# Routed expert blocks: hidden transposes between the two halves of the next block's gate|up products, outputs ahead of the hidden rounding

## The chip, the cores and the metric

The kernel runs on one core of a Trainium2 chip. The metric is the device time of one execution in microseconds, lower is better. TensorE's clock is granted at one of two levels, 1.2 or 2.4 GHz; the profile shows the granted clock as a share of the full one.

## The reference

Two transformer-like blocks run one after the other over 512 tokens of width 1024, in float32. The change lies in the mixture of experts that ends the first block: 64 experts, 8 of them for each token, each with gate, up and down weights.

```python
def expert_block(acc, blk):
    tok, wt, e = blk
    yb = swiglu(h_pad[tok], w_e_gate[e], w_e_up[e], w_e_down[e]) * wt[:, None]
    return acc.at[tok].add(yb), None
```

Here `swiglu(x, wg, wu, wd)` is `(silu(x @ wg) * (x @ wu)) @ wd`, with 1024 inputs, 256 hidden values and 1024 outputs. The rows of an expert are padded to blocks of 128. Before and behind this stage lie attention, gating and projection stages, and a second block with its own experts (PEER), which the change does not touch.

## The kernel before

The function `experts` does the mixture of experts. It works on blocks of 128 rows: T = 4 blocks of the shared expert (b = 0 to 3) and NR = 95 routed blocks (b = 4 to 98, NB = 99). The routed blocks are 64 "base" blocks, one for each expert, and 31 "over" blocks for rows beyond 128 of one expert, in the order base, base, over, ... Which expert an over block belongs to is known only at run time, so its weights come by indirect DMAs that POOL issues; those of base blocks come by plain DMAs of the SP queue.

Each block has three weight units of 1 MB (128 x 2048 float32): two halves of gate|up, and one for down. Every matmul is done in three passes of reduced precision. So ScalarE rounds a unit to `w_hi` (`high`, L1595, 1.9 us) and VectorE subtracts it to get `w_lo` (`low`, L1741, 2.3 us). The same is done for the gathered rows (`x_high` L1621, `x_low` L1759) and the hidden rows (`hidden_high` L1607, `hidden_low` L1753). Five slots hold gate|up units and two hold down units; a slot is refilled once TensorE's products have read it.

A block b goes through these steps. TensorE transposes its rows (`turn_x`, 8 transposes into `ps_x`, L1970) three blocks ahead. `gate_up(b)` makes 24 products of 512 columns, 12 for each half, into `ps_gu` (L1936 to L1938); each half waits for its own unit's `w_lo`. ScalarE applies silu (`silu`, L1601), VectorE multiplies by up into `hidden` (`multiply`, L1748). TensorE transposes `hidden` (`turn_hidden`, 2 transposes into `ps_h`, L1961). ScalarE and VectorE split it (`hidden_high`, `hidden_low`). `down(b)` makes 12 products into `ps_d`. ScalarE scales them with the rows' weights into `block_out` (`out`, two halves, L1615), and POOL adds them to DRAM with an indirect scatter-add (`put`, L1559). A scatter-add is issued only when the one before it has landed.

The order on each engine is written out by hand, and each engine works through its queue in that order. In iteration b of the loop over routed blocks:

- TensorE: `turn_hidden(b)`, both halves of `gate_up(b + 1)`, `turn_x(b + 3)`, `down(b)`. A `gate_up(T)` stands ahead of the loop.
- ScalarE: `hidden_high(b)`, `out(b - 1)`, two gate|up conversions, `silu(b + 1)`, `x_high(b + 3)`, one down conversion.
- VectorE: `hidden_low(b)`, two gate|up subtractions, `multiply(b + 1)`, `x_low(b + 3)`, one down subtraction.
- POOL: over loads of gate|up units that are free (L1542), the gathers of rows and block weights for b + 7 (L1527, L1531), an over load of a down unit, `put(b)`.

The conversions in iteration b are those of the gate|up units of block b + 2 and of the down unit of block b + 1.

Of the kernel before, what the change touches and what calls it, by code (L numbers as in the profile page):

```python
# [1288 lines left out]
NB = T + NR  # L1289
# [60 lines left out]
def experts(core, a, keep, scratch):  # L1350
# [25 lines left out]
    def slot(n):  # L1376
        w, part = units[n]
        return (2 * w + part) % RING_GU if part < 2 else RING_GU + w % RING_DN
# [101 lines left out]
    def w_of(b):  # L1480
        return 0 if b < T else b - T + 1
# [10 lines left out]
    with (core.psum("ps_x", [P, D], F32) as ps_x, core.psum("ps_gu", [P, 2, 2 * FF], F32) as ps_gu,  # L1492
# [99 lines left out]
        def _(act):  # L1592
            def high(n):
                arrived(act, n)
                nc.scalar.activation(w_hi[:, slot(n), :], w_raw[:, slot(n), :], ACT.Copy).then_inc(hi_done.sem, 1)  # L1595

            def silu(b):
                act.wait_ge(gu_mm.sem, 2 * b + 2)
                if b >= 2:
                    act.wait_ge(hid_done.sem, b - 1)  # L1600
                nc.scalar.activation(sg[:, b % 2, :], ps_gu[:, b % 2, 0:FF], ACT.Silu).then_inc(silu_done.sem, 1)  # L1601

            def hidden_high(b):
                act.wait_ge(h_turned.sem, b + 1)
                if b >= 2:
                    act.wait_ge(dn_mm.sem, 2 * (b - 1))
                nc.scalar.activation(h_hi[:, b % 2, :], ps_h[:, b % 2, 0:FF], ACT.Copy).then_inc(h_hi_done.sem, 1)  # L1607

            def out(b):
                if b >= NO:  # L1610
                    act.wait_ge(stored[b % NO].sem, 16 * (b // NO))
                for h in range(2):
                    act.wait_ge(dn_mm.sem, 2 * b + h + 1)
                    weight = 1.0 if b < T else wslot[:, at_row[b - T]:at_row[b - T] + 1]
                    nc.scalar.activation(ob[:, b % NO, h * S:(h + 1) * S], ps_d[:, h, :], ACT.Copy, scale=weight) \  # L1615
                        .then_inc(out_done.sem, 1)

            def x_high(b):
                act.wait_ge(x_turned.sem, b - T + 1)
                act.wait_ge(gu_mm.sem, 2 * (b - T) + 2)  # L1620
                nc.scalar.activation(x_hi[:, :, b % 4 * P:(b % 4 + 1) * P],  # L1621
                                     ps_x[:].rearrange("p (k t) -> p k t", k=KD), ACT.Copy).then_inc(xT_hi_done.sem, 1)
# [46 lines left out]
                x_high(b)  # L1669
            silu(T)  # L1670
            for b in range(T, NB):
                hidden_high(b)
                if b > T:
                    out(b - 1)
                ready = [n for n in range(3 * (b - T) + 8, 3 * (b - T) + 11) if n < len(units)]
                for n in ready:
                    if units[n][1] < 2:
                        high(n)
                if b + 1 < NB:
                    silu(b + 1)  # L1680
                if b + 3 < NB:
                    x_high(b + 3)
                for n in ready:
                    if units[n][1] == 2:
                        high(n)
# [248 lines left out]
        def _(pe):  # L1934
            def three(out, s_hi, s_lo, m_hi, m_lo, first, last):
                nc.tensor.matmul(out, s_hi, m_hi, start=first, stop=False)  # L1936
                nc.tensor.matmul(out, s_hi, m_lo, start=False, stop=False)  # L1937
                return nc.tensor.matmul(out, s_lo, m_hi, start=False, stop=last)  # L1938

            def gate_up(b, halves=(0, 1)):  # L1940
                at = slice(b % 4 * P, (b % 4 + 1) * P)
                if b >= T:
                    pe.wait_ge(xT_lo_done.sem, b - T + 1)
                if b >= 2:
                    pe.wait_ge(hid_done.sem, b - 1)
                for half in halves:
                    n = number[w_of(b), half]
                    s = slot(n)
                    pe.wait_ge(lo_done.sem, n + 1)
                    for j in range(4):  # L1950
                        k, cols = 4 * half + j, slice(j * 2 * FF, (j + 1) * 2 * FF)
                        last = three(ps_gu[:, b % 2, :], x_hi[:, k, at], (x_lo_all if b < T else x_lo)[:, k, at], w_hi[:, s, cols],
                                     w_lo[:, s, cols], k == 0, k == KD - 1)
                    last.then_inc(gu_mm.sem, 1)

            def turn_hidden(b):
                pe.wait_ge(hid_done.sem, b + 1)
                if b >= 2:
                    pe.wait_ge(h_lo_done.sem, b - 1)
                for j in range(2):  # L1960
                    last = nc.tensor.transpose(ps_h[:, b % 2, j * P:(j + 1) * P], hid[:, b % 2, j * P:(j + 1) * P],  # L1961
                                               ident[:])
                last.then_inc(h_turned.sem, 1)

            def turn_x(b):
                pe.wait_ge(x_in[b % 4].sem, 32 * ((b - T) // 4 + 1))
                if b > T:
                    pe.wait_ge(xT_lo_done.sem, b - T)
                for k in range(KD):
                    last = nc.tensor.transpose(ps_x[:, k * P:(k + 1) * P], xb[:, b % 4, k * P:(k + 1) * P], ident[:])  # L1970
                last.then_inc(x_turned.sem, 1)

            def down(b):
                n = number[w_of(b), 2]
                s = slot(n)
                pe.wait_ge(h_lo_done.sem, b + 1)
                pe.wait_ge(lo_done.sem, n + 1)
                for h in range(2):
                    if b >= 1:
                        pe.wait_ge(out_done.sem, 2 * b - 1 + h)  # L1980
                    for k in range(2):
                        cols, of = slice(k * D + h * S, k * D + (h + 1) * S), slice(k * P, (k + 1) * P)
                        last = three(ps_d[:, h, :], h_hi[:, b % 2, of], h_lo[:, b % 2, of], w_hi[:, s, cols],
                                     w_lo[:, s, cols], k == 0, k == 1)
                    last.then_inc(dn_mm.sem, 1)
# [55 lines left out]
                turn_x(b)  # L2041
            gate_up(T)
            for b in range(T, NB):
                turn_hidden(b)
                if b + 1 < NB:
                    gate_up(b + 1)
                if b + 3 < NB:
                    turn_x(b + 3)
                down(b)
# [986 lines left out]
```

## Time and profile before

| | us |
|---|---|
| Median of three runs | 4083.94 |
| Lowest and highest | 4059.62, 4099.17 |
| The profiled execution | 4067.6 |
| Its span in the trace | 4065.4 |

| Engine | busy us | share of the span |
|---|---|---|
| TensorE (PE) | 3760.4 | 92% |
| VectorE (DVE) | 2431.7 | 60% |
| ScalarE (ACT) | 1731.3 | 43% |
| GpSimd (POOL) | 675.0 | 17% |

The shares are means over all stages; what one stage is bound by is to be read in windows of its own. In rows of a timeline the first number is the start and the second the duration, in us, and the brackets at the end hold the time for which the engine stood idle before, and what ended it. PEld is the load of the weights of a matmul, which overlaps the matmuls. Each matmul is shown for longer than its place in the pipeline; their pace is read from the starts.

### The profile page before, as it was taken

How to read it: one execution, taken by the hardware profiler on the slowest of the kernel's cores; microseconds unless marked ns; L12 is line 12 of the kernel's file. 1: busy time of each engine (PE TensorE's matmuls, PEld its weight loads, DVE VectorE, ACT ScalarE, POOL GpSimd, SP SyncE). 2: the span in 40 equal slices, each digit the busy share in tenths (PEclk: the TensorE clock that was granted, in tenths of full speed). 3: DMA queues.
4: the chain of work that ended last, by engine and by line, in shares of the span. 5: the costliest groups of instructions: out<-in, count | busy, mean ns of one | idle time of the engine just before them, and what ended most of it. 6: DMA issues, size and time to landing. Idle time of an engine off the chain costs nothing. (4 is left out here: it accounts for less than half of the span.)

```text
span 4065.4 us, 47036 instructions
## 1 busy us (share of the span) xinstructions
PE 3760.4 (92%) x18652; PEld 3092.3 (76%) x18652; DVE 2431.7 (60%) x3754; ACT 1731.3 (43%) x1981; POOL 675.0 (17%) x390
## 2 busy tenths in 40 slices
PE   7999986699999999959879887999999999999999
PEld 5887865477877887847667676888888887888887
DVE  3563534678888888944375444997666634444444
ACT  3332512378888888842132223333333332222222
POOL 0002000166666777500000000000000000000000
PEclk9999978799999999979888898999999999999999
DMA  5452023277777777732121021444455555555554
GB/s 181 136 186 76 1 75 144 79 268 245 246 260 238 264 245 265 238 117 83 34 68 42 26 79 67 137 135 142 148 197 190 188 173 196 200 187 194 200 186 176
DMA packets 261385, 641.62 MB, mean 158 GB/s; under 512 B 49104, under 2 KB 162528, under 8 KB 218288
## 3 DMA queue, kind: packets, MB, share of 16 engines
q1 hardware_dynamic: 216800, 599.61, 42.2%
q0 software_dynamic: 44368, 39.01, 4.5%
q8 instruction: 149, 2.44, 0.2%
q14 instruction: 68, 0.56, 0.0%
HBM read 673.51 MB, written 125.33 MB: 196 GB/s over the span
## 5 line engine op out<-in xcount | busy, mean ns | idle before, releaser
L1741 DVE TENSOR_TENSOR w_lo<-w_raw,w_hi 128x2048 fp32r<-128x2048 f32 x288 | 652.9, 2290 | 120.1 <-ACT w_hi L1595 119.9
L1595 ACT ACTIVATE w_hi<-w_raw 128x2048 fp32r<-128x2048 f32 x288 | 543.5, 1919 | 60.7 <-DMA w_raw<-in_e_w,over_rows 57.1
L2690 DVE TENSOR_TENSOR w_lo<-w_raw,w_hi 128x2048 fp32r<-128x2048 f32 x128 | 293.2, 2291 | 350.5 <-ACT w_hi L2627 350.4
L2627 ACT ACTIVATE w_hi<-w_raw 128x2048 fp32r<-128x2048 f32 x128 | 245.3, 1916 | 527.9 <-DMA w_raw<-in_peer_u 281.7
L1283 PE MATMUL ps_peer<-peer_xT_hi,w_hi 128*128 128x512 f32 x1024 | 408.2, 399 | 4.0 <-DVE w_lo L2690 4.0
L1283 PE MATMUL ps_peer<-w_hi,coef_hi 128*128 128x512 f32 x1024 | 399.7, 390 | 4.4 <-DVE coef_lo L2787 4.4
L1284 PE MATMUL ps_peer<-w_lo,coef_hi 128*128 128x512 f32 x1024 | 399.4, 390 | 0.0
L1284 PE MATMUL ps_peer<-peer_xT_lo,w_hi 128*128 128x512 f32 x1024 | 399.3, 390 | 0.0
L1285 PE MATMUL ps_peer<-w_hi,coef_lo 128*128 128x512 f32 x1024 | 399.3, 390 | 0.0
L1285 PE MATMUL ps_peer<-peer_xT_hi,w_lo 128*128 128x512 f32 x1024 | 399.3, 390 | 0.0
L1936 PE MATMUL ps_gu<-w_hi,h2T_hi 128*128 128x512 f32 x792 | 321.7, 406 | 0.7 <-DVE w_lo L1741 0.7
L543 DVE TENSOR_TENSOR w_lo<-w,w_hi 128x1024 fp32r<-128x1024 f32 (+5 forms) x130 | 171.8, 1332 | 245.2 <-ACT w_hi L529 244.4
L1937 PE MATMUL ps_gu<-w_lo,h2T_hi 128*128 128x512 f32 x792 | 313.0, 395 | 0.0
L1938 PE MATMUL ps_gu<-w_hi,h2T_lo 128*128 128x512 f32 x760 | 300.5, 395 | 0.0
L529 ACT ACTIVATE w_hi<-w 128x1024 fp32r<-128x1024 f32 (+5 forms) x130 | 147.7, 1144 | 355.3 <-DMA w<-in_w_in 234.4
L1559 POOL DMA_INDIRECT expert_rows<-block_out,slot_token x95 | 206.5, 2173 | 129.4 <-DMA expert_rows<-block_out,slot_token 51.5
L1283 PEld LDWEIGHTS ps_peer<-w_hi,coef_hi 128*128 128x128 f32 x1024 | 192.9, 188 | 45.3 <-issue 4.8
L1283 PEld LDWEIGHTS ps_peer<-peer_xT_hi,w_hi 128*128 128x128 f32 x1024 | 192.9, 188 | 43.0 <-DVE w_lo L2690 5.2
L1284 PEld LDWEIGHTS ps_peer<-w_lo,coef_hi 128*128 128x128 f32 x1024 | 192.9, 188 | 40.1
L1285 PEld LDWEIGHTS ps_peer<-peer_xT_hi,w_lo 128*128 128x128 f32 x1024 | 192.5, 188 | 40.6
L1285 PEld LDWEIGHTS ps_peer<-w_hi,coef_lo 128*128 128x128 f32 x1024 | 192.9, 188 | 39.9
L1284 PEld LDWEIGHTS ps_peer<-peer_xT_lo,w_hi 128*128 128x128 f32 x1024 | 192.8, 188 | 37.8
(499 smaller groups left out, 7621.7 us busy)
## 6 DMA issues: line engine op xcount, KB each, us to landing
w_raw<-in_e_w SPq DMA_DIRECT2D x195, 1024.0 KB, 6.7
w_raw<-in_peer_u SPq DMA_DIRECT2D x64, 1024.0 KB, 5.9
w_raw<-in_peer_v SPq DMA_DIRECT2D x64, 1024.0 KB, 4.9
acts<-act_out SPq DMA_DIRECT2D x64, 512.0 KB, 6.5
gates<-gate_tile SPq DMA_DIRECT2D x8, 4096.0 KB, 15.3
act_back<-acts SPq DMA_DIRECT2D x64, 512.0 KB, 5.8
gates_back<-gates SPq DMA_DIRECT2D x64, 512.0 KB, 7.0
w<-in_w_in SPq DMA_DIRECT2D x60, 512.0 KB, 4.8
```

Of the source, the lines that this page charges most:

```text
L543: nc.vector.tensor_tensor(half_of(w_lo, b, half), half_of(w, b, half), half_of(w_hi, b, half).bitcast(F32), ALU.subtract) \
L1283: nc.tensor.matmul(out, w_hi, x_hi, start=first, stop=False)
L1284: nc.tensor.matmul(out, w_hi, x_lo, start=False, stop=False)
L1285: return nc.tensor.matmul(out, w_lo, x_hi, start=False, stop=last)
L1559: nc.gpsimd.indirect_dma_start(out=scratch["expert_rows"], out_offset=bass.IndirectOffsetOnAxis(ap=tok[:, r:r + 1], axis=0), in_=ob[:, b % ...
L1595: nc.scalar.activation(w_hi[:, slot(n), :], w_raw[:, slot(n), :], ACT.Copy).then_inc(hi_done.sem, 1)
L1741: nc.vector.tensor_tensor(w_lo[:, slot(n), :], w_raw[:, slot(n), :], w_hi[:, slot(n), :].bitcast(F32), ALU.subtract).then_inc(lo_done.sem, 1)
L1936: nc.tensor.matmul(out, s_hi, m_hi, start=first, stop=False)
L1937: nc.tensor.matmul(out, s_hi, m_lo, start=False, stop=False)
L1938: return nc.tensor.matmul(out, s_lo, m_hi, start=False, stop=last)
L2627: nc.scalar.activation(w_hi[:, n % 2, :], w[:, n % 2, :], ACT.Copy).then_inc(w_hi_done.sem, 1)
L2690: nc.vector.tensor_tensor(w_lo[:, n % 2, :], w[:, n % 2, :], w_hi[:, n % 2, :].bitcast(F32), ALU.subtract) \
```

## The change

In the loop over routed blocks, half 0 of `gate_up(b + 1)` moves ahead of `turn_hidden(b)` on TensorE, and half 1 stays behind it. On ScalarE `out(b - 1)` moves ahead of `hidden_high(b)`. Nothing else is changed, and each engine has the same instructions as before.

```diff
@@ ScalarE, in experts
             for b in range(T, NB):
-                hidden_high(b)
                 if b > T:
                     out(b - 1)
+                hidden_high(b)
@@ TensorE, in experts
             gate_up(T)
             for b in range(T, NB):
+                if b + 1 < NB:
+                    gate_up(b + 1, (0,))
                 turn_hidden(b)
                 if b + 1 < NB:
-                    gate_up(b + 1)
+                    gate_up(b + 1, (1,))
                 if b + 3 < NB:
                     turn_x(b + 3)
                 down(b)
```

## Rows read from the trace of the kernel before

**Rows 1.** Windows: start:end, length, then busy us and instructions of each engine, clock, DMA.

```profile
817.00:1736.42 919.42, 889.20 (x4308) 733.03 (x4309) 795.44 (x560) 776.74 (x746) 631.39 (x365) 0.99 0.77 253
```

**Rows 2.** Line L1961 on TensorE, 800 to 1740 us: durations, starts, idle time before.

```profile
L1961 PE MATMUL ps_h<-ident,hidden x190: 270/272/476, 817.0 to 1736.5; 128*128 128x128 f32 x190
...
  DVE hidden L1748: 31.2, 21
```

**Rows 3.** Timeline of TensorE: first hidden transposes, products, an undisturbed block.

```profile
817.00 0.45 PE L1961 MATMUL ps_h<-ident,hidden 128*128 128x128 f32 x2 [0.93 <-DVE hidden L1748]
...
1208.23 0.39 PE L1937 MATMUL ps_gu<-w_lo,h2T_hi 128*128 128x512 f32 x1
1208.46 0.39 PE L1938 MATMUL ps_gu<-w_hi,h2T_lo 128*128 128x512 f32 x1
...
1313.92 0.38 PE L1961 MATMUL ps_h<-ident,hidden 128*128 128x128 f32 x2
1319.60 1.04 PE L1970 MATMUL ps_x<-ident,x 128*128 128x128 f32 x8
1323.24 0.38 PE L1961 MATMUL ps_h<-ident,hidden 128*128 128x128 f32 x2
```

**Rows 4.** Timeline of ScalarE, then VectorE, in the block that starts at 1313.92.

```profile
1314.34 0.39 ACT L1607 ACTIVATE hidden_hi<-ps_h 128x256 fp32r<-128x256 f32 x1 [0.16 <-PE ps_h L1961]
1314.62 1.26 ACT L1615 ACTIVATE block_out<-ps_d,block_weights 128x512 f32<-128x512 f32 x2
1315.76 3.73 ACT L1595 ACTIVATE w_hi<-w_raw 128x2048 fp32r<-128x2048 f32 x2
...
1321.60 1.91 ACT L1595 ACTIVATE w_hi<-w_raw 128x2048 fp32r<-128x2048 f32 x1
...
1317.73 4.50 DVE L1741 TENSOR_TENSOR w_lo<-w_raw,w_hi 128x2048 fp32r<-128x2048 f32 x2 [0.88 <-ACT w_hi L1595]
1322.14 0.41 DVE L1748 TENSOR_TENSOR hidden<-silu_gate,ps_gu 128x256 f32<-128x256 f32 x1
```

**Rows 5.** Timeline of TensorE, ScalarE and VectorE in the block that starts at 1202.95.

```profile
1202.95 0.44 PE L1961 MATMUL ps_h<-ident,hidden 128*128 128x128 f32 x2
...
1210.63 1.91 ACT L1595 ACTIVATE w_hi<-w_raw 128x2048 fp32r<-128x2048 f32 x1 [3.85 <-DMA w_raw<-in_e_w,over_rows]
...
1214.78 0.42 DVE L1748 TENSOR_TENSOR hidden<-silu_gate,ps_gu 128x256 f32<-128x256 f32 x1
...
1215.25 0.44 PE L1961 MATMUL ps_h<-ident,hidden 128*128 128x128 f32 x2 [2.76 <-DVE hidden L1748]
...
1218.44 0.42 DVE L1753 TENSOR_TENSOR hidden_lo<-ps_h,hidden_hi 128x256 fp32r<-128x256 f32 x1
```

**Rows 6.** Waits from 830 to 1735 us: in total, times, longest.

```profile
ACT w_hi L1595 <- DMA w_raw<-in_e_w,over_rows: 57.1, 36, 4.2
...
POOL expert_rows L1559 <- DMA expert_rows<-block_out,slot_token: 39.1, 20, 5.1
```

**Rows 7.** Windows, TensorE alone: start:end, length, busy, granted clock, DMA share, GB/s.

```profile
1300.00:1310.00 10.00, 8.05 (x30) 0.83 0.50 155
```

**Rows 8.** Timeline of TensorE: the longest wait, and that ahead of 1303.

```profile
1067.02 0.44 PE L1961 MATMUL ps_h<-ident,hidden 128*128 128x128 f32 x2 [3.05 <-DVE hidden L1748]
...
1302.94 0.56 PE L1961 MATMUL ps_h<-ident,hidden 128*128 128x128 f32 x2 [1.95 <-DVE hidden L1748]
```

**Rows 9.** Timeline of VectorE (one row) and POOL: loads and scatter-adds.

```profile
1188.03 4.52 DVE L1741 TENSOR_TENSOR w_lo<-w_raw,w_hi 128x2048 fp32r<-128x2048 f32 x2 [0.83 <-ACT w_hi L1595]
...
1190.87 2.60 POOL L1542 DMA_INDIRECT w_raw<-in_e_w,over_rows  x1 [1.23 <-PE ps_gu L1938]
...
1257.11 3.52 POOL L1559 DMA_INDIRECT expert_rows<-block_out,slot_token  x1 [0.30 <-issue]
...
1306.20 1.61 POOL L1559 DMA_INDIRECT expert_rows<-block_out,slot_token  x1 [1.48 <-DMA expert_rows<-block_out,slot_token]
...
1740.36 1.55 POOL L1559 DMA_INDIRECT expert_rows<-block_out,slot_token  x1 [7.48 <-DMA expert_rows<-block_out,slot_token]
```

## The prediction

> **What bounds the kernel now.** I began with the page: TensorE is busy for 92% of the span, but that is a mean over stages, and the change touches only the loop over routed blocks. The windows of busy time put that loop between 817.0 and 1736.4 us, with TensorE busy for 889.2 of 919.4 us, VectorE for 795.4 and ScalarE for 776.7 [rows 1]. So all three engines are nearly full, and TensorE is the bound wherever it doesn't wait. The line of the hidden transposes shows 190 of them, two for each of 95 blocks, and TensorE idle in front of them 21 times, 31.2 us in all, always for the product `hidden` of VectorE [rows 2]. They are most of what TensorE loses in the loop.
>
> The timeline gives the length of an undisturbed block: one hidden transpose starts at 1313.92, the next at 1323.24, so 9.32 us [rows 3]. The `ps_x` transposes start 5.68 us after the hidden ones, and from them to the next hidden transposes it is 3.64 us. Products follow one another every 0.23 us (1208.23 and 1208.46), so a half of gate|up (12 products) lasts 2.73 us, and so do the 12 down products. The `ps_x` transposes are then 3.64 - 2.73 = 0.91 us.
>
> Why is `hidden` late 21 times? In an undisturbed block (start 1313.92) ScalarE does hidden_high at +0.42, the output at +0.70, both gate|up conversions from +1.84 to +5.57, and the down conversion at +7.68 [rows 4]. VectorE subtracts behind it from +3.81 to +8.30 and multiplies at +8.22 to +8.63. The next hidden transpose is at +9.32, which leaves 0.69 us. In the block that starts at 1202.95 the conversion of the second gate|up unit starts only at 1210.63, +7.68, after 3.85 us of waiting for an overflow expert's weights; `hidden` starts at 1214.78 and TensorE waits 2.76 us, until 1215.25 [rows 5]. So the wait begins with a DMA (57.1 us of ScalarE waits in 36 places, [rows 6]), and goes through conversion, silu, VectorE's subtraction and the product: transposes can run 1215.25 - 1210.63 = 4.62 us after that conversion starts.
>
> **What can be had.** 94 intervals lie between the first and the last hidden transposes, 919.4 us [rows 1, 2]. Undisturbed they would be 94 x 9.32 = 876.1, less 2 x 0.91 for the last two, which have no `ps_x` transposes: 874.3. The excess is 45.1 us, and the wait of 0.93 us at 817.00 [rows 3] is ahead of it: 46.0 us. It splits so: 31.2 us of waits; a restart of some 0.2 us for each (12.30 us from 1202.95 to 1215.25 [rows 5] is 9.32 + 2.76 + 0.22), 4.6 us; and the clock. Six times after such a wait the granted clock falls for some 3.4 us to 1.2 GHz, half of 2.4 (0.83 over 1300 to 1310 is a deficit of 0.17 x 10 us [rows 7], and the wait before it, 1.95 us at 1302.94, is in [rows 8]), each 1.7 us, 10 us together. 31.2 + 4.6 + 10 = 45.8 us, which agrees.
>
> **TensorE's part of the change.** No product or transpose is added or removed; the number of changes between transposes and products stays four a block, and the waits that the second half repeats are already met. Block length stays 9.32 us. But the transposes of block b now start 2.73 us into the block, so the product `hidden` may be 2.73 us later without a wait. Of the 21 waits only three are over that: the largest is 3.05 us (at 1067.02 [rows 8]), the smallest of them the 2.76 us of [rows 5]. At most 3 x 0.32 = 1.0 us of them is left. The first, at 817.00, goes since half 0 of the next block needs nothing from this one.
>
> **What is late next: ScalarE's queue.** hidden_high(b) can start at 2.73 + 0.42 = +3.15 instead of +0.42, and the conversions are queued behind it. The output of b-1 (1.14 us from its start to the next instruction's) is moved in front and fills part of that gap. Undisturbed: hidden_high 3.15, conversions 3.43 to 7.16, silu 7.1, `ps_x` conversion 7.4, down conversion 8.3 to 10.2, output 10.2 to 11.4, and the next hidden_high can't start before 3.15 + 9.32 = 12.47. ScalarE's cycle closes with 1.1 us to spare. This wait of ScalarE costs nothing as long as VectorE's results are in time: VectorE follows the conversions by 1.97 us (1317.73 against 1315.76), so unit 0 of gate|up is subtracted from 5.4 to 7.7 and wanted at 9.32 (1.6 us to spare; before, it was done at 6.1 and wanted at 9.5); unit 1 is done at 9.9 and wanted at 9.32 + 2.95 = 12.3; the product is done at 10.2 and wanted at 12.05, 1.8 us to spare instead of 0.69; hidden_low of the next block is done by 14.0 and wanted by down at 9.32 + 5.68 + 0.91 = 15.9, or 16.0 with the change to products.
>
> In the late case of rows 5: unit 1's conversion at +7.68 gives transposes at 7.68 + 4.62 = 12.30, wanted at 12.05: 0.25 us (0.03 without the restart). Behind it VectorE does hidden_low until 1218.44 + 0.42 = 1218.86, which is +15.91; down wants it at +16.04. So the new order moves the limit to two places that are met almost together, and the down product is the closer one if the weights come later still.
>
> **POOL and the DMA queues.** Weight slots are released at the same place (+5.7, the end of half 1) or 0.2 us earlier (half 0), outputs leave ScalarE at +0.9 to +2.1, as before. SP's own loads wait on the same events. But POOL is a chain of its own: over-weights, gathers and the scatter-add of the output in one queue. From 1257.11 to 1306.20 it issued scatter-adds five times over, 9.82 us apart [rows 9], slower than 9.32. There, a wait of TensorE that is taken away doesn't make the next weights earlier. The wait of 1.95 us at 1302.94 then comes nearer to the 2.73 by five blocks' lag of 0.5 us each: up to 1.95 + 2.5 = 4.5 us, 1.7 beyond it. I take one such case and the 1.0 us above, some 2 us left over in all (2.7 at most), and 2 us for one more fall of the clock: 4 us. The bounds are nothing and the 24 us of rival 1.
>
> POOL's instructions also seem to wait for VectorE's subtractions of weights: the overflow load at 1190.87 took 2.60 us and ended at 1193.47, 0.92 us behind the subtractions that run to 1192.55 [rows 9]. The Trainium skill (SBUF — State Buffer, "SBUF: two separate sides") says that a VectorE operation with two SBUF inputs and a GpSimd one that reads SBUF take a shared port pair as an exclusive lock, whichever comes first. With that rule the trace agrees. It speaks against the change: a VectorE that no longer idles leaves POOL fewer openings. That is part of rival 1.
>
> **The end of the loop.** The last hidden_high now stands behind an output, some 0.5 us. It is covered: the scatter-add at 1740.36 waited 7.48 us for the one ahead [rows 9]. If that cover went, 0.5 us is the price. Nothing behind 1753 changes.
>
> **Sum.** 46.0 - 4 = 42 us, against the profiled execution's 4067.6 us (span 4065.4 and 2.2 around it): 4025.6. The median shown, 4083.9, is 16 us above that execution, the three runs spread over 40 us. I keep the difference: 4083.9 - 42 = 4042 us.
>
> **Rivals.**
> 1. POOL's pace becomes the bound. For it: 9.82 us a block in the stretch above, 39.1 us of POOL waits for earlier scatter-adds [rows 6]. Against it: the overflow load at 1190.87 begins with a POOL wait of 1.23 us for TensorE's product [rows 9], and most first loads of an overflow expert do, so POOL catches up. If half the 94 blocks run at 9.82, 47 x 0.5 = 24 us are given back: gain 22, 4062 us.
> 2. The wait only moves: with weights later than +7.8, down waits for hidden_low, which on VectorE stands behind three subtractions. The margin is 0.13 us. If the idle time returns there, the gain is the first blocks and part of the clock, 0 to 10 us: 4079 us. Against it: the same row meets its limit as it is.
> 3. Slower: hidden_high blocks ScalarE's conversions. It decides when ScalarE waits over 1.1 us a block for weights: then each further microsecond lengthens the block. At 2 us on every block, (2.0 - 1.1) x 94 = 85 us less the 42 gained: 4127 us. Against it: 57.1 us of such waits over 95 blocks is 0.6 each, and two thirds of the blocks have no overflow loads.
> 4. The 16 us between the profiled execution and the median are the same waits; then they go too: 4026 us.
>
> **Chances.** Forecast 0.64, rival 1 0.16, rival 2 0.09, rival 3 0.05, rival 4 0.06. A change of about 1% (41 us) is what can be told from none, and the forecast lies on that edge. 0.38 of its 0.64 with rival 4 is faster, 0.44; slower is rival 3, 0.05; the rest is within 1%, 0.51. The forecast's own range with the runs' scatter is 4024 to 4058; to leave out no more than 2 in 10 it is 4020 to 4070, most of rival 1 included.
>
> **What would show it.** Intervals of hidden transposes of 9.32 us, with the sum from first to last near 879 us; waits on `hidden` under 3 us in total; hidden_high starting some 3.1 us into the block with ScalarE idle about 1.1 us in front of it; the granted clock of the stage at 1.00. Wrong if `ps_d` shows waits for hidden_lo or `ps_gu` for w_lo of more than a few microseconds, if the interval itself isn't 9.32, or if scatter-adds run without ever waiting for ScalarE.

## The result, and the profile after

| | kernel before | changed kernel |
|---|---|---|
| median, us | 4084.84 (22 runs) | 4057.54 (22 runs) |
| lowest and highest | 4059.62, 4154.91 | 4040.70, 4089.36 |
| profiled span, us | 4065.4 | 4067.8 |
| loop in the profiled execution, first to last hidden transposes | 919.4 | 891.7 |

The ratio is 0.9951, 95% interval 0.9930 to 0.9971: faster by 20 us (the medians lie 27 us apart). A second series of 12 runs gave 0.9922 (0.9894 to 0.9951), 32 us. The forecast was 42 us. So the direction is right and the size is too large: the first interval ends at 29 us, the second reaches from 20 to 43.

The two profiled spans are the same although the loop is 27.7 us shorter. The windows show where that went. The columns are start:end, length, TensorE busy, granted clock, DMA share, GB/s. First the kernel before, ahead of the loop:

```profile
0.00:817.00 817.00, 705.29 (x3861) 0.90 0.32 110
350.00:550.00 200.00, 187.75 (x1316) 0.84 0.10 37
```

Then the changed kernel, whose loop starts 27.8 us later, of which 2.7 belong to the change:

```profile
844.84:1736.52 891.68, 881.72 (x4298) 0.99 0.80 260
0.00:844.84 844.84, 733.39 (x3873) 0.87 0.31 107
350.00:550.00 200.00, 187.02 (x1245) 0.76 0.09 30
```

Between 350 and 550 us, in a stage that the change does not touch, TensorE was granted 0.76 of its clock here and 0.84 there. Over the profiled executions of this study that share runs from 0.76 to 0.87 in this stage, and with it the start of the loop from 845 to 815 us; the profiled execution of ScalarE's part alone, below, has 0.60 and 902 us, and it was slow: the ratios leave out such executions, over 1.5% above the fastest of their kernel. A profiled span says little about this change for that reason; the length of the loop does, and is used below. Where the transposes stand in the new place, the first of them is 2.7 us into the loop, and these 2.7 us are added for comparison: 894.4 us here. The kernel before needs 919.4 + 0.9 (its wait at 817.00) = 920.3, so 25.9 us are gained in the loop of this execution.

What answers to [rows 2] and [rows 6], from the waits of the changed kernel between 800 and 1745 us (us in total, times, longest):

```profile
PE ps_h L1961 <- DVE hidden L1748: 9.5, 4, 4.2
...
PE ps_d L1936 <- DVE hidden_lo L1753: 6.2, 3, 2.9
...
ACT hidden_hi L1607 <- PE ps_h L1961: 93.6, 79, 2.6
POOL expert_rows L1559 <- DMA expert_rows<-block_out,slot_token: 83.6, 38, 7.2
...
ACT w_hi L1595 <- DMA w_raw<-in_e_w,over_rows: 34.5, 13, 6.5
```

The 21 waits for `hidden` are 3 now, 8.6 us in place of 31.2 (the fourth of the first row stands ahead of the loop; of the three for hidden_lo one is in it, 1.4 us, one ahead of it, and one of 1.96 us behind it, at the last down product, where the kernel before waits 1.98 us too). ScalarE's waits for overflow weights fell from 36 to 13, but the longest grew from 4.2 to 6.5 us. POOL waits twice as long for its scatter-adds (39.1 before), and hidden_high now waits for the transposes in most blocks, as it was meant to.

An undisturbed block, from TensorE's timeline (answers to [rows 3]):

```profile
1208.70 0.38 PE L1961 MATMUL ps_h<-ident,hidden 128*128 128x128 f32 x2
1211.69 1.03 PE L1970 MATMUL ps_x<-ident,x 128*128 128x128 f32 x8
1218.08 0.38 PE L1961 MATMUL ps_h<-ident,hidden 128*128 128x128 f32 x2
```

and from ScalarE's and VectorE's (answers to [rows 4]):

```profile
1209.12 0.39 ACT L1607 ACTIVATE hidden_hi<-ps_h 128x256 fp32r<-128x256 f32 x1 [1.24 <-PE ps_h L1961]
1209.41 3.71 ACT L1595 ACTIVATE w_hi<-w_raw 128x2048 fp32r<-128x2048 f32 x2
...
1214.18 1.93 ACT L1595 ACTIVATE w_hi<-w_raw 128x2048 fp32r<-128x2048 f32 x1
1215.98 1.28 ACT L1615 ACTIVATE block_out<-ps_d,block_weights 128x512 f32<-128x512 f32 x2
...
1211.35 4.49 DVE L1741 TENSOR_TENSOR w_lo<-w_raw,w_hi 128x2048 fp32r<-128x2048 f32 x2 [0.88 <-ACT w_hi L1595]
1215.76 0.41 DVE L1748 TENSOR_TENSOR hidden<-silu_gate,ps_gu 128x256 f32<-128x256 f32 x1
```

The product is done at 1216.17 and TensorE wants it at 1218.08: 1.9 us to spare where it was 0.69. ScalarE stands idle 1.24 us in front of hidden_high and nothing waits for it. But the block is 9.37 us long, not 9.32.

The two waits that make most of what is left, 4.18 and 4.14 us, look alike. The second, in the four timelines:

```profile
1565.24 1.91 ACT L1595 ACTIVATE w_hi<-w_raw 128x2048 fp32r<-128x2048 f32 x1 [6.43 <-DMA w_raw<-in_e_w,over_rows]
...
1569.87 0.69 PE L1961 MATMUL ps_h<-ident,hidden 128*128 128x128 f32 x2 [4.14 <-DVE hidden L1748]
...
1555.35 2.28 DVE L1741 TENSOR_TENSOR w_lo<-w_raw,w_hi 128x2048 fp32r<-128x2048 f32 x1
...
1552.39 3.05 POOL L1559 DMA_INDIRECT expert_rows<-block_out,slot_token  x1 [2.69 <-DMA expert_rows<-block_out,slot_token]
1555.75 2.80 POOL L1542 DMA_INDIRECT w_raw<-in_e_w,over_rows  x1 [0.30 <-issue]
```

This is the chain of [rows 5] with a larger lag: POOL waits 2.69 us for a scatter-add to land, its next one takes 3.05 us, and only then comes the overflow load, 2.80 us long. Its weights are converted at 1565.24, 9.0 us behind the hidden transposes at 1556.20; these stand 2.7 us into the block, so 11.7 us behind the place where the old order starts a block, against 7.7 in [rows 5].

### The profile page after: what moved, and what is told of

It reads as the page before. It is cut to its first block and busy times, and to the rows that moved or that the text cites. A ratio compares the mean times of both kernels' runs of the same rounds, so it can differ in the third digit from the quotient of the medians.

```text
span 4067.8 us, 47130 instructions
## 1 busy us (share of the span) xinstructions
PE 3781.7 (93%) x18652; PEld 3112.2 (77%) x18652; DVE 2426.8 (60%) x3754; ACT 1714.0 (42%) x1981; POOL 683.1 (17%) x390
## 5 line engine op out<-in xcount | busy, mean ns | idle before, releaser
L1595 ACT ACTIVATE w_hi<-w_raw 128x2048 fp32r<-128x2048 f32 x288 | 542.5, 1916 | 38.5 <-DMA w_raw<-in_e_w,over_rows 34.5
L1559 POOL DMA_INDIRECT expert_rows<-block_out,slot_token x95 | 220.4, 2320 | 134.8 <-DMA expert_rows<-block_out,slot_token 88.7
```

Source lines behind the costliest of these rows:

```text
L1559: nc.gpsimd.indirect_dma_start(out=scratch["expert_rows"], out_offset=bass.IndirectOffsetOnAxis(ap=tok[:, r:r + 1], axis=0), in_=ob[:, b % ...
```

## The experiments

All lengths of the loop are from one profiled execution each; ratios are to the kernel before, with 95% intervals. In the table the loop of each version, with 2.7 us added where the transposes stand in the new place (marked +). In the old order the waits for `hidden` count the first one too, 0.93 us in front of the loop. The changed kernel and TensorE's part alone stand there twice, and their two executions show how far one loop can be from the next of the same kernel: 9 and 1.5 us.

| version | loop, us | block, us | waits for hidden | ratio |
|---|---|---|---|---|
| before | 919.4 | 9.32 | 21, 31.2 us | 1 |
| changed | 894.4 + | 9.37 | 3, 8.6 | 0.9951 |
| changed, again | 885.4 + | 9.37 | 2, 4.1 | 0.9922 |
| TensorE's part | 893.4 + | 9.37 | 4, 6.9 | 0.9924 |
| TensorE's part, again | 894.8 + | 9.37 | 4, 7.1 | 0.9901 |
| ScalarE's part | 932.3 | 9.32 | 22, 43.3 | 1.0032 |
| changed, no overflow loads | 879.3 + | 9.37 | 0 | 0.9928 |
| before, no overflow loads | 875.8 | 9.32 | 2, 1.2 | 0.9897 |
| changed, lighter POOL | 882.7 + | 9.37 | 1, 0.9 | 0.9913 |
| before, lighter POOL | 887.7 | 9.32 | 11, 11.0 | 0.9949 |

**Which part of the change acts.** First TensorE's part alone, with ScalarE in the old order:

```diff
+                if b + 1 < NB:
+                    gate_up(b + 1, (0,))
                 turn_hidden(b)
                 if b + 1 < NB:
-                    gate_up(b + 1)
+                    gate_up(b + 1, (1,))
```

> Only TensorE's part of the change: half 0 of the next block's gate|up ahead of the hidden transposes; ScalarE keeps hidden_high(b) ahead of out(b - 1). Theory A (the later place of the transposes is what takes the waits away; the order on ScalarE only fills the gap): the output now stands behind hidden_high, so ScalarE starts the conversions some 1.1 us later, at about +4.6 instead of +3.45, and its cycle of 8.25 us still closes within 9.4. The waits for hidden stay few (under 10 us in all), but the spare time of 1.8 us shrinks to about 0.7, so between a third and all of the whole change's gain: ratio 0.995 to 0.999. Theory B (the order on ScalarE is what matters): no gain or a loss, ratio 1.000 to 1.005, with new TensorE waits for hidden or w_lo on most blocks. On the length of an undisturbed block: if 9.37 us comes from the place of the transposes it is 9.37 here too; if from ScalarE's order, 9.32.

Measured: 0.9924 (0.9897 to 0.9951), 4 waits for `hidden` of 6.9 us, block 9.37 us. So theory A has the waits and the block, and its ratio of 0.995 to 0.999 was too cautious: the product `hidden` has 0.75 us to spare in the median block, as it foretold, in place of 1.91 with both parts, and that is enough. Then ScalarE's part alone:

```diff
-                hidden_high(b)
                 if b > T:
                     out(b - 1)
+                hidden_high(b)
```

> Only ScalarE's part: out(b - 1) ahead of hidden_high(b), TensorE as before. Theory A: hidden_high starts some 1.1 us later in a block and nothing waits for it before the down products; the product hidden is as late as before, so some 20 TensorE waits of some 30 us in all remain and the ratio is 0.999 to 1.001. Theory B (the order on ScalarE brings the gain): waits under 15 us, ratio 0.995. Undisturbed block: 9.32 us if its length depends on the place of the transposes, 9.37 if on ScalarE's order.

Measured: 1.0032 (1.0000 to 1.0064), just above the 0.999 to 1.001 of theory A, with 22 waits of 43.3 us and an undisturbed block of 9.32 us. (These waits and the loop of 932.3 us are from the execution with 0.60 of the clock at 350 to 550 us, so that they are more than before is not put down to the order.) So the place of the transposes brings the whole gain, and brings the longer block as well; the order on ScalarE brings nothing by itself. Whether it costs something was looked at again, with both versions on one chip.

> The changed kernel once more, beside the next run on the same chip, to see what ScalarE's part is worth. Theory A (it only fills a gap): the same as TensorE's part alone within 0.2%, ratio to the kernel before 0.993 to 0.996, loop 890 to 898 us. Theory H (moving the output in front costs, since a late hidden_high then delays the conversions of the next block): slower than TensorE's part alone by 0.3%, as the first two results, 0.9951 and 0.9924, would have it.

> TensorE's part alone once more, beside the changed kernel on the same chip. Theory A: ratio 0.993 to 0.996, loop within 3 us of the changed kernel's. Theory H: ratio 0.990 to 0.993, loop shorter by 3 us or more.

Measured: the changed kernel 0.9922 (0.9894 to 0.9951), TensorE's part alone 0.9901 (0.9865 to 0.9937). In both pairs TensorE's part alone is ahead by 0.2 to 0.3%, and in both the intervals overlap. Its ratio is where theory H had it, and the loops say the contrary: 882.7 and 892.1 us as they stand, so the changed kernel's is the shorter one here, by 9 us. Neither theory has both right, and whether ScalarE's part costs something stays open. What the second execution of the changed kernel does show is how much its loop varies: 885.4 us + against 894.4 +, with 2 waits of 4.1 us in place of 3 of 8.6.

**Is it the overflow weights?** The loads of the overflow units are left out, and their conversions work on what lies in the slot of `w_lo` (part of the edit):

```diff
             def over_weights(n):
-                if not over(n):
-                    return
+                return
@@ arrived, which the conversions wait on
+        if over(n):
+            unit_used(eng, before(n))
+            return
```

> The changed kernel without the 93 indirect loads of overflow experts' weights: those blocks convert what lies in the slot, so their outputs aren't the reference's; every conversion, product and scatter-add is still made. Theory A (the waits left over come from late overflow weights, behind a lagging POOL queue): no TensorE wait for hidden over 0.5 us in the loop, no fall of the clock in it, 94 intervals of 9.37 us, the loop from first to last hidden transposes 879 us, some 12 us shorter than the 891.7 us of the changed kernel. Theory C (scatter-adds or base weights hold the loop as well): waits remain, over 5 us in all.

> The kernel before without the same 93 loads (outputs of overflow blocks aren't the reference's; all other work is made). Theory A: the 31 us of waits for hidden come from late overflow weights, so all but 2 us of them and the six falls of the clock go: loop 874 to 877 us instead of 919.4, ratio to the kernel before 0.989 to 0.990. That would make the old order as fast as the new one, or 4 us faster by its block of 9.32 us. Theory D (the old order is too tight by itself, 0.7 us of spare time, whatever the loads): 10 us of waits or more remain.

Measured: 879.3 us + without one wait in the new order, and 875.8 us in the old. Both are what theory A gave. The windows of the two, in that order, with the granted clock in the place behind the count:

```profile
827.98:1704.54 876.56, 876.56 (x4298) 1.00 0.79 262
```

```profile
819.85:1695.67 875.82, 875.38 (x4309) 1.00 0.80 263
```

So 919.4 - 875.8 = 43.6 us of the old loop, its six falls of the clock included, hang on these 93 loads. Without them the old order's loop is the shorter of the two, by 3.5 us (the ratios, 0.9897 and 0.9928, have intervals that overlap); the change is worth something only while weights come late. The old order's 0.7 us to spare is enough by itself, which ends theory D.

It isn't their bytes that come late. The software DMA queue, which has all that POOL issues, over the whole execution (packets, MB, share of 16 engines' time), in the kernel before and in the same without the loads:

```profile
q0 software_dynamic: 44368, 39.01, 4.5%
```

```profile
q0 software_dynamic: 30976, 35.82, 4.2%
```

The 93 loads, for units of 1 MB, moved 3.2 MB together, so all but about three of them carried next to nothing with these inputs, and still each takes its turn in POOL's queue (its median time to landing is 6.8 us) and lets the conversion wait.

**Why are they late? Two orders on POOL.** In the first, the load that half 0 releases is issued ahead of the scatter-add of the block before:

```diff
             for b in range(T, NB):
                 for n in refills:
-                    if freed(n) == b and units[before(n)][1] < 2:
+                    if freed(n) == b and units[before(n)][1] == 0:
                         over_weights(n)
+                if b > T:
+                    put(b - 1)
+                # then, as above, the loads released by half 1
...
-                put(b)
```

> The changed kernel with one swap on POOL: the overflow load that half 0 releases is issued ahead of the scatter-add of the block before, not behind it. All work is made. Theory A (the waits left over are overflow weights issued late behind a scatter-add that waits for its predecessor): the second gate|up unit of an overflow expert is issued 2 to 5 us earlier, the two waits of 4 us and the small ones go, and the loop is 879 to 882 us where the changed kernel needs 894.4 (counted from the end of the first gate|up products). Ratio to the kernel before about 0.990. Theory C (POOL's total work is too much for a block of 9.37 us, wherever the load stands): the lag moves to gathers or down weights, new waits on ps_d or ps_x, and the loop stays over 888 us.

> The kernel before with the same swap on POOL, TensorE and ScalarE in the old order. Theory A: the second unit lands at about +3 us instead of +4 to +8 in the block that converts it, and the old order needs it at +4.7, so most of the 31 us of waits go: 0 to 8 us are left, the loop is 876 to 886 us instead of 919.4, ratio 0.989 to 0.992, so as good as or better than the change with the swap, because its undisturbed block is 0.05 us shorter. Theory D (the old order has too little spare time): over 12 us of waits stay and it is slower than the changed kernel with the swap by 0.2% or more.

Both expectations of theory A missed. With the swap the changed kernel gives 0.9982 (0.9959 to 1.0004) and a loop of 918.2 us +, as theory C had it (over 888, waits on `ps_d`); the old one gives 1.0039 (1.0017 to 1.0060) and 938.9 us, with 24 waits for `hidden` of 38.5 us in the loop and 6 at down. That is what theory D forecast for it, though not for D's reason, since without the loads the old order is not too tight. The waits moved to another place. From the waits of the changed kernel with the swap, 840 to 1700 us, and its timelines of TensorE and ScalarE at the first long one:

```profile
PE ps_d L1941 <- DVE hidden_lo L1758: 27.6, 6, 6.1
```

```profile
934.91 0.79 PE L1941 MATMUL ps_d<-w_hi,hidden_hi 128*128 128x512 f32 x1 [5.51 <-DVE hidden_lo L1758]
...
930.29 1.91 ACT L1600 ACTIVATE w_hi<-w_raw 128x2048 fp32r<-128x2048 f32 x1 [8.69 <-DMA w_raw<-in_e_w,over_rows]
```

Now a down unit is late, ScalarE waits 8.69 us for it ahead of the output and the next hidden_high, and TensorE's idle time is in front of down. Lag that one load is spared fell to the next. The second order leaves the loads where they are and gathers the block weights for b + 3 in front of POOL's wait for the `ps_x` transposes, rather than those for b + 7 behind it (part of the edit):

```diff
                 if b + 7 < NB:
+                    take_weight(b + 3)
                     pool.wait_ge(x_turned.sem, b + 3 - T + 1)
                     take(b + 7)
```

> A complete version, built on the changed kernel: POOL gathers the block weights for block b + 3 ahead of its wait for the ps_x transposes, where it often stands idle, instead of those for b + 7 behind that wait; the output waits for them through four semaphores of their own. POOL's work stays the same. Theory C (POOL's queue lags because its work is near a block's length): the gather fills POOL's waits for TensorE (38 us in 21 places in the changed kernel's loop), but in the lagging stretches there are no such waits, so the lag shrinks by at most the 1.9 us of one gather at the start of a stretch: the waits of 4 us become 2 to 4 us, the loop (with 2.7 us for the later first transposes) is 885 to 894 us instead of 894.4. Theory G (the lag is only a matter of order): they go, loop 880 to 884 us.

> The same move of POOL's weight gathers, on TensorE's part alone (ScalarE in the old order). Expected within 3 us of the version on the whole change if ScalarE's order is worth nothing; 3 to 10 us faster if hidden_high ahead of the output helps in the blocks where ScalarE is late.

Measured: 0.9923 (0.9895 to 0.9952) with a loop of 896.5 us +, and 0.9944 (0.9915 to 0.9972) with 898.1 us +. The first loop misses both theories, C (885 to 894) by 2.5 us and G (880 to 884) by 12.5. Neither version is faster than the one that it was built on (0.9922 and 0.9901 on the same chip), so this order didn't help either; that no other order would, two tries don't show.

**Less work on POOL.** The 95 gathers of the block weights are left out, so that the outputs are scaled with zero:

> The changed kernel without POOL's gather of the block weights (95 indirect DMAs of 512 bytes, 1.6 us and 0.3 us of issue each on POOL); the outputs are then scaled with zero and aren't the reference's, all overflow loads and scatter-adds are made as before. It takes 1.9 of some 8.2 us of POOL work a block away and leaves the loads where they stand. Theory C (POOL's total work per block is close to a block's length, so its queue lags for stretches and hands the overflow weights over late): the two waits of 4 us and the small ones go, POOL's waits for scatter-adds to land may stay, the loop is 879 to 881 us. Theory F (the scatter-adds' landing, not POOL's work, makes the lag): the waits of 4 us stay, the loop is 888 to 895 us.

> The kernel before without the same gathers (outputs scaled with zero). Theory C: the second gate|up unit of an overflow expert is issued about 2 us earlier in each of the three blocks behind it and the 31 us of waits for hidden shrink to under 10 us; the loop is 876 to 888 us instead of 919.4, and the old order is as fast as the new one or faster. Theory F: waits of over 20 us stay, since each second unit stands behind a scatter-add as before, and the loop is over 900 us.

Measured: 882.7 us + (0.9913, 0.9882 to 0.9944) and 887.7 us (0.9949, 0.9921 to 0.9976). In the new order one wait for `hidden` is left, and one at down of 1.7 us, both at the start of the loop; in the old order 11.0 us of waits in place of 31. Both loops are where theory C put them or within 2 us of it; that the old order would be as fast as the new one missed by 5 us. The old order carries this reading, with a loop 31.7 us shorter. In the new order 882.7 is 11.7 us under the first execution of the changed kernel, but only 2.7 under the second, and the ratios don't tell them apart. The waits of the changed version with lighter POOL, 850 to 1700 us:

```profile
POOL expert_rows L1555 <- DMA expert_rows<-block_out,slot_token: 104.7, 41, 6.7
...
ACT w_hi L1591 <- DMA w_raw<-in_e_w,over_rows: 16.5, 8, 3.6
```

POOL still waits for scatter-adds to land, 104.7 us, more than in the changed kernel. (In the old order these waits fell too, from 39.1 to 23.7 us over 830 to 1735 us.) Nor do the transfers get quicker with 95 fewer of them: the median time to landing stays 6.8 us for the overflow loads in the old order, and goes from 7.8 to 7.4 us for its scatter-adds. So theory F falls: it isn't the landing, it is POOL's work that makes the weights late. Every block in the pattern has one overflow load on POOL beside two gathers and a scatter-add.

How the lag runs can be read from the starts of the scatter-adds. In the kernel before, that of block 24 starts 12.1 us behind the block's hidden transposes, those of blocks 25 to 27 at 13.1, 13.6 and 16.6; then TensorE waits 3.05 us at 1067.02, and blocks 28 to 30 have 16.2, 13.8 and 12.1. In the changed kernel (2.7 us added) blocks 74 to 78 have 13.2, 14.8, 16.2, 17.7 and 18.8, with no wait of TensorE, until that of 4.14 us; block 81 has 12.3. The lag also comes down where TensorE doesn't wait (16.5 at block 53, 12.4 at block 58). So TensorE's waits let POOL catch up, but are not all that does.

**Why is the block longer?** Two calls of gate_up, one behind the other, in the old order:

```diff
                 turn_hidden(b)
                 if b + 1 < NB:
-                    gate_up(b + 1)
+                    gate_up(b + 1, (0,))
+                    gate_up(b + 1, (1,))
```

> The kernel before with gate_up(b + 1) written as two calls, half 0 then half 1, one behind the other and nothing between them: it only repeats two waits that are already met. If the 0.05 us of the longer undisturbed block come from these repeated waits, it is 9.37 us here; if they come from the third fresh run of products in a block (behind the transposes, behind the ps_x transposes, and at the step from down to gate|up), it stays at 9.32 us.

Measured: 9.32 us. The repeated waits cost nothing. The starts of the products tell more. Averaged over the undisturbed blocks (52 of the kernel before, 83 of the changed one), the 24 products of gate|up behind the transposes take 5.544 us in the old order, 2.820 for the first 12 and 2.724 for the rest. In the new one half 0, which comes behind down, takes 2.750 and half 1, behind the transposes, 2.852, together 5.602, so 0.058 more. The 12 down products take 2.851 and 2.844. A fresh run of products is a cause for 0.026 of it at most: half 0 at the start of its own run against the last 12 of the old one. The other 0.032 is in the 12 products that stand behind the hidden transposes in both orders. There the old order is at 0.227 us from one start to the next after the third gap, and the new one stays at 0.224 to 0.236 up to the ninth. Why is open; no run changed it alone.

**The transposes still later.** Both halves ahead of turn_hidden(b), in the changed kernel:

> The changed kernel with the hidden transposes behind both halves of the next block's gate|up products: the product hidden may come 5.5 us later than in the old order. Theory A says that more room for hidden is no use once hidden_high and hidden_low can't be ready for down: transposes at +5.5, only the ps_x transposes (0.9 us) before down, hidden_high at +5.9 and hidden_low at +6.4 at best, so TensorE waits some 0.5 to 1.5 us in front of down on every block, and ScalarE's cycle moves with it: block 9.9 to 10.8 us, ratio 1.010 to 1.035. Theory E (room for hidden is all that counts, and VectorE's queue is free enough): block 9.37 us and fewer waits than in the changed kernel, ratio 0.991. If a run of products that starts afresh costs 0.05 us, the block without its waits has two such runs less one: 9.32 us.

Measured: 1.0160 (1.0133 to 1.0188), a block of 10.62 us, inside what theory A gave; no wait for `hidden` at all. Its waits from 850 to 1710 us:

```profile
ACT hidden_hi L1607 <- PE ps_h L1961: 199.7, 81, 2.5
...
PE ps_gu L1936 <- DVE w_lo L1741: 58.3, 81, 0.7
...
PEld ps_d L1936 <- DVE hidden_lo L1753: 24.1, 81, 0.3
```

ScalarE's queue stands at hidden_high for 2.5 us in every block, the conversions behind it come late, and TensorE waits for w_lo and for hidden_lo 81 times in 81 blocks. This is the third rival, brought about by going further on the same way.

## Why the prediction was right and wrong

**What could be had: right.** 46.0 us were worked out from intervals, waits and falls of the clock. The old order without overflow loads needs 875.8 us where 874.3 was the ideal.

**The place of the transposes: right.** `hidden` may come 2.7 us later, the waits that begin with a late gate|up unit of an overflow expert go, hidden_high starts at +3.15 (1209.12 less the start of the block 2.73 before 1208.70), ScalarE has 1.2 us to spare (1.1 foretold), the product has 1.9 (1.8). The end of the loop cost little: behind the last transposes the two spans have 2329.0 and 2331.3 us.

**"Block length stays 9.32 us": wrong.** It was argued from the count of changes between transposes and products, which does stay four. The longer block was put at nothing, and it measured 94 x 0.053 = 5 us, which is 879.3 less 874.3. It comes with TensorE's part alone and not with two calls in the old place, so it is the place of the transposes; what in the products makes it is open. The prediction had named an interval that isn't 9.32 as a sign of being wrong.

**"4 us" for what is left over: too small.** This term measured 894.4 - 879.3 = 15.1 us in the profiled execution of the result and 885.4 - 879.3 = 6.1 us in the second. In the first it is 1.8 us at a down product (the second of the two limits that stood almost together), 4.3 and 4.3 us at the two long waits, 0.4 at a short one, and 3.9 us of clock behind the long ones, so 10.8 us where the sum had 2 for waits and 3.9 where it had 2 for the clock. The working took the lag from a stretch of the old trace, 0.5 us a block over five blocks, and allowed for one case of up to 1.7 us. In the changed kernel the scatter-adds of blocks 74 to 78 fall behind by 5.6 us in four blocks, and the load at the end is 6.4 us late where the longest wait for one had been 4.2.

46.0 - 5.0 - 15.1 = 25.9 us for the profiled loop, 34.9 us for the second one, against a forecast of 42. The two ratios give 20 and 32 us, 6 and 3 less than the loops; one loop for each series, with 9 us between them, doesn't say where these are.

**The rivals.** The first, POOL's pace, was given 0.16, with a gain of 22 us; it is the one that came about, as stretches of lag and not as a pace of every block. Its mechanism is shown by the runs with less work on POOL, in the old order above all. The second, down waiting for hidden_low, happened once in the changed kernel and became the main wait with the swap on POOL. The fourth, that the 16 us between the profiled execution and the median were the same waits, is not borne out: the loop of the kernel before took 919.4 and, with two calls, 918.1 us, while the start of the loop varied by tens of microseconds with the clock of the stage ahead.

**VectorE and POOL.** The row at 1555.75 fits the lock on the shared ports that the prediction names, as [rows 9] did: the load starts during the subtraction that runs to 1557.63 and ends 0.92 us behind it. The Trainium skill (SBUF — State Buffer, "SBUF: two separate sides") has the pair of ports locked for a whole instruction, so that a POOL instruction that starts behind a subtraction waits for its end. The whole loop of the changed kernel agrees: 25 overflow loads that start outside VectorE's weight subtractions take 0.99 us in the median, and 66 that start inside one take 1.91, with their end 0.92 us behind that of the subtraction. What the prediction made of it didn't come: counted above 1.0 us for a load or gather and 1.6 for a scatter-add, their times without an overlap at the start, these delays are 2.2 us of a block in the kernel before and 2.3 in the changed one. A VectorE that idles less took hardly more of POOL's time. No run took these delays away, so what they are worth is open.

## What to carry to other kernels

A wait that is removed can also be the time in which another queue catches up. Before it is counted as gained, ask how full the queue is that feeds the stage: here POOL's instructions took 6.7 of 9.3 us a block (631.39 us over 94, [rows 1]), some 8 with about 0.3 us of issue for each of the four, and its lag came back as fewer but longer waits. A swap on such a queue moved the lag to the next load; less work on it took most of the lag away. And count a queue's work in instructions, not in bytes: the loads that came late here moved almost none. Where a kernel's clock varies in a stage that isn't touched, compare the length of the stage that is.

## What the runs showed that was not expected

The same 24 products of gate|up took 5.544 us behind one another and 5.602 in two places, and more than half of the difference is in the 12 behind the transposes, which stand there in either order.

The granted clock of TensorE in one untouched stage (350 to 550 us) was between 0.76 and 0.87 over 15 executions of nearly the same program there, with the loop starting between 845 and 815 us. That is as much as the change gained. In one more, that of the kernel with ScalarE's part alone, whose span was 4160.7 us, it was 0.60:

```profile
0.00:901.86 901.86, 789.62 (x3860) 0.80 0.29 99
350.00:550.00 200.00, 189.32 (x1013) 0.60 0.07 23
```
